# Three weight subtractions of the last attention head moved from VectorE to GpSimd

## The diff under test

The three calls that make the low parts leave VectorE's list in the last turn. GpSimd gets them at the end of its attention list, each with its wait for the high part. The product is told that pieces 0, 1 and 2 are made by GpSimd, so that TensorE waits for another semaphore for them. Piece 3 stays on VectorE, and so do all low parts elsewhere.

```diff
@@ att_dve
                     pt_out(dve, dve.tensor_copy, 1, s_ptd, i, n)
-                    if last and n in SPLIT_STEPS:
-                        out0.g.w_lo(dve, SPLIT_STEPS.index(n))
                     if n >= 1:
                         norm_out(i, n - 1)
@@ att_pool
             turns(pool, turn)
+            for n in range(len(SPLIT_STEPS)):
+                out0.g.w_lo(pool, n)
@@ OutProj
-            def __init__(self, tag, xt, w, hi_at, x_at, tile_pe=None, tile_act=None, x_ready=None):
+            def __init__(self, tag, xt, w, hi_at, x_at, tile_pe=None, tile_act=None, x_ready=None, on_pool=()):
...
-                self.g = TileProduct([w[0], w[1]], hi, xh, xl, self.s_take)
+                self.g = TileProduct([w[0], w[1]], hi, xh, xl, self.s_take, on_pool)
...
-        out0 = OutProj("out0", yt0, A["w_out_e"], (64, 72, 80, 16), (88, 96), yt_pe, yt_act)
+        out0 = OutProj("out0", yt0, A["w_out_e"], (64, 72, 80, 16), (88, 96), yt_pe, yt_act, on_pool=(0, 1, 2))
```

## The computation

```python
def causal_block_attention(q, k, v):          # 8 heads, blocks of 128 queries
    ...
        s = jnp.einsum('bqhd,bkhd->bhqk', q_blk, k).astype(jnp.float32) * scale
        s = jnp.where(key_idx[None, :] <= q_idx[:, None], s, NEG_INF)
        pr = jax.nn.softmax(s, axis=-1).astype(v.dtype)
        return jnp.einsum('bhqk,bkhd->bqhd', pr, v)
...
def conv_mla_mixer(...):
    ...
    y_b = causal_block_attention(q, k, v)
    return jnp.concatenate([y_a, y_b], axis=-1) @ w_out
```

## The kernel as it stood

| | |
|---|---|
| time, median of 3 runs | 2420.72 us (2420.03 to 2421.62) |
| the profiled execution's own time | 2415.92 us |
| its span | 2414.1 us |
| mean granted clock of TensorE | 0.976 |
| busy: TensorE, its weight loads | 2290.3 us (95%), 1843.1 us (76%) |
| busy: VectorE, ScalarE, GpSimd | 1584.3 us (66%), 1323.8 us (55%), 385.6 us (16%) |
| chain of work that ended last | TensorE 92%, VectorE 2%, ScalarE 2%, DMA 2%, issue 1% |

### Profiler output for the unedited kernel

How to read it: one execution, slowest core, us unless ns; L and a number is a source line. 1 busy time by engine, 2 the same in 40 slices (tenths; PEclk the granted TensorE clock), 3 DMA queues, 4 the chain that set the end, 5 groups by cost and what they waited for, 6 DMA issues and landing times.

```text
span 2414.1 us, 29990 instructions
## 1 busy us (share of the span) xinstructions
PE 2290.3 (95%) x10880; PEld 1843.1 (76%) x10880; DVE 1584.3 (66%) x1421; ACT 1323.8 (55%) x1368; POOL 385.6 (16%) x343
## 2 busy tenths in 40 slices
PE   6999999899999999999959999999999999999687
PEld 5778566678688888888848877887688888888576
DVE  6172334533698888888865423535798888888764
ACT  4311334432388778787843333222778778788633
POOL 1100111000112122121123101000112122121130
PEclk8999999989999999999979999999999999999889
DMA  4100202001699999999961322214899999999741
GB/s 181 52 23 6 77 9 103 1 18 44 236 395 385 384 385 390 390 383 383 382 273 58 124 86 80 72 44 157 336 387 385 389 384 385 384 382 382 288 159 78
DMA packets 148200, 546.76 MB, mean 226 GB/s; under 512 B 18816, under 2 KB 20608, under 8 KB 143776
## 3 DMA queue, kind: packets, MB, share of 16 engines
q1 hardware_dynamic: 126304, 499.60, 54.3%
q0 software_dynamic: 19520, 37.79, 4.1%
q10 hardware_dynamic: 2304, 8.39, 0.9%
HBM read 524.73 MB, written 54.53 MB: 240 GB/s over the span
## 4 chain that ended last, share of the span: by engine, by line
PE 92%; DVE 2%; ACT 2%; DMA 2%; issue 1%; POOL 0%; SPq 0%; ACTq 0%; DVEq 0%; POOLq 0%
PE banks L1650 14%; PE banks L1652 14%; PE banks L1651 14%; PE banks L2276 8%; PE banks L300 5%; PE banks L302 5%; PE banks L301 5%; PE banks L602 3%; PE banks L604 3%; PE banks L603 3%; PE banks L894 2%; PE banks L1629 2%; PE banks L931 2%; PE banks L1359 2%; PE banks L575 2%
## 5 line engine op out<-in xcount | busy, mean ns | idle before, releaser
L1616 DVE TENSOR_TENSOR m__lo<-ring,m__hi 128x2048 fp32r<-128x2048 f32 x384 | 862.6, 2287 | 118.7 <-ACT m__hi L1613 118.5
L1613 ACT ACTIVATE m__hi<-ring 128x2048 fp32r<-128x2048 f32 x384 | 721.2, 1911 | 95.5 <-PE banks L1652 90.0
L1650 PE MATMUL banks<-m__hi,m__xh 128*128 128x512 f32 x1024 | 405.1, 396 | 7.3 <-DVE m__xl L1769 5.6
L1652 PE MATMUL banks<-m__hi,m__xl 128*128 128x512 f32 x1024 | 400.0, 391 | 0.0
L1651 PE MATMUL banks<-m__lo,m__xh 128*128 128x512 f32 x1024 | 399.7, 390 | 0.0
L1650 PEld LDWEIGHTS banks<-m__hi,m__xh 128*128 128x128 f32 x1024 | 192.9, 188 | 46.7 <-DVE m__xl L1769 6.0
L1652 PEld LDWEIGHTS banks<-m__hi,m__xl 128*128 128x128 f32 x1024 | 192.6, 188 | 40.5
L1651 PEld LDWEIGHTS banks<-m__lo,m__xh 128*128 128x128 f32 x1024 | 192.9, 188 | 38.2
L1816 POOL DMA_INDIRECT y_dram<-m__y,idx_y x64 | 65.3, 1020 | 880.5 <-ACT m__y L1742 880.5
L1650 PE MATMUL banks<-m__hi,m__hh 128*128 128x512 f32 x496 | 193.1, 389 | 0.0
L1652 PE MATMUL banks<-m__hi,m__hl 128*128 128x512 f32 x496 | 193.0, 389 | 0.0
(11 more groups left out here) (306 smaller groups left out, 3908.3 us busy)
## 6 DMA issues: line engine op xcount, KB each, us to landing
ring<-w_gate SPq DMA_DIRECT2D x128, 1024.0 KB, 9.9
ring<-w_up SPq DMA_DIRECT2D x128, 1024.0 KB, 11.5
ring<-w_down SPq DMA_DIRECT2D x128, 1024.0 KB, 10.2
p_rows<-y_dram SPq DMA_DIRECT2D x16, 1024.0 KB, 8.2
ring<-w_in_o SPq DMA_DIRECT2D x16, 1024.0 KB, 5.9
xn_dram<-m_n_xn SPq DMA_DIRECT2D x16, 512.0 KB, 2.6
p_dram<-m_g_stage ACTq DMA_DIRECT2D x16, 512.0 KB, 3.3
ring<-w_ple_gate SPq DMA_DIRECT2D x8, 1024.0 KB, 9.9
```

The source lines that it names most:

```text
L1613: eng.activation(self.hi[:, slot, :], src, ACT.Copy).then_inc(self.s_hi.sem, 1)
L1616: eng.tensor_tensor(self.lo[:, slot, :], src, self.hi[:, slot, :].bitcast(F32), ALU.subtract)\
L1650: pe.matmul(o, xhk, wh_, start=st, stop=False)
L1652: ins = pe.matmul(o, xlk, wh_, start=False, stop=en)
```

## Measured

The kernel now needs 0.59% less time.

| | before | after |
|---|---|---|
| time, median | 2420.38 us (2419.43 to 2421.62, 4 runs) | 2405.40 us (2404.05 to 2407.00, 4 runs) |
| ratio after to before | | 0.9941, 95% interval 0.993 to 0.9953 |
| the profiled execution's own time | 2415.92 us | 2407.00 us |
| its span | 2414.1 us | 2405.1 us |
| mean granted clock of TensorE | 0.976 | 0.979 |

The kernel is faster by 15.0 us, 0.6%.

What follows compares the result with a forecast made beforehand. The prediction took the chain of waits through the last attention head as the bound: 7 us from earlier transposes plus 1.5 us of TensorE's clock make 8.5 us, so 2412.2 us, range 2408.5 to 2417.

Steps and rivals of the forecast that it cites:

- The exponential at 471.61 can then start when the high part is done: Last head, first piece: ScalarE's next exponential starts near 468.3 instead of 471.61, 3.3 us earlier.
- Behind the second piece little is added: Last head, second piece: TensorE was busy itself there, so little time is gained; no number given.
- the 3.9 us come back for the most part: Last head, third piece: the exponential's wait of 3.88 us on ScalarE is mostly regained.
- I put the transposes about 7 us earlier: End of the last head: TensorE's transposes at 490.06 come about 7 us earlier, the sum's first term.
- I count 1.5 us: TensorE's clock after its standstill, 490 to 501: worth up to 3 or 4 us, counted as 1.5 us.
- the pause ahead of the projection might put the low clock into the projection: Before the output projection: the remaining pause may move the low clock there, so the clock term is only 1.5 us.
- VectorE's small operations stand still while GpSimd subtracts: Strongest way to slower: each piece holds the loop 4.7, not 2.3 us; 2428 us; slower by over 0.2%: 0.04.
- The forecast's estimate of 4.7 us for a subtraction of 128x2048: GpSimd's low parts: 4.7 us for 2048 elements a row, third piece done near 485, before the projection needs it.

## Looking back

### Why the prediction was wrong in size

**What decided the outcome.** VectorE works through its list in order. In three steps of the last head it waited for ScalarE's high part, 1.6 to 2.4 us, and then subtracted, 2.3 us, before it took the row maximum that ScalarE's next exponential and then TensorE wait for. The kernel with the change but with wait and a subtraction of the same size put back on VectorE, while GpSimd still makes the low parts that are used, took 2420.0 us, ratio to the kernel before 1.0001 (0.9992 to 1.0011). That hold is therefore the whole cause of the 15.0 us, in two ways: directly, since the loop stands, and through TensorE's clock, which was granted low after TensorE's standstills. The change was forecast as faster by 8.5 us, 2412.2 us, range 2408.5 to 2417; it took 2405.4 us. The gain came in the way forecast, but both terms of the sum were too small: 7 us for the loop's standstill, where the traces show 8.7 to 9.8, and 1.5 us for the clock, where they show 2.2 to 4.1; and the sum was read from an execution 4.5 us faster than the median.

All offsets below are counted from the last exponential of 128x256, the last one ahead of the change. The kernel before was traced twice: the first trace, which the forecast used, is of an execution of 2415.9 us, the second of one of 2420.5 us, close to its median.

**"The exponential at 471.61 can then start when the high part is done": right.** It starts at 468.86, without idle time behind the high part, and 3.4 us earlier (8.56 us before, 5.11 us after).

**"Behind the second piece little is added": wrong.** TensorE was busy there, but at the low clock, and the row maximum did not wait for it but for VectorE's second subtraction:

```profile
475.45 2.29 DVE L267 TENSOR_TENSOR ring_lo<-ring,out_hi 128x2048 fp32r<-128x2048 f32 x1 [1.62 <-ACT out_hi L263]
...
478.05 0.95 DVE L990 TENSOR_REDUCE mix_rt<-banks 128x1 f32<-128x768 f32 x1
...
479.03 0.90 ACT L960 ACTIVATE mix_yt<-banks,mix_rt 128x768 f32<-128x768 f32 x1 [3.62 <-DVE mix_rt L990]
```

This exponential comes 6.35 us earlier after the change (15.98 us in both traces of before, 9.63 after), so 2.9 us were added.

**At the third piece "the 3.9 us come back for the most part": too much for the trace that was used.** The exponential of 128x1024 comes 8.7 us earlier (25.18 and 16.46 us), so this piece added 2.4 us; against the second trace (26.24) it added 3.4. After the change its row maximum waits 1.47 us for TensorE's scores.

**"I put the transposes about 7 us earlier": mis-sized.** It was 8.7 us against the first trace (27.01 and 18.30 us), and 9.8 us against the second (28.08).

**"I count 1.5 us" for the clock: this is the term that failed by the largest factor.** Between the last transposes and the projection's first matmul the time fell from 11.4 us in the first trace of before, and 12.2 in the second, to 7.9 us. With unread matmuls put into TensorE's standstills of the kernel before and everything else left, that stretch is 7.9 us too, so those 3.5 to 4.3 us are the clock's. (As a whole that kernel took 2416.7 us, with 0.998 to 1.0001 for its ratio to before: its unread matmuls also hold up the transposes behind them, by about 2 us.) The forecast set against them that the pause ahead of the projection might put the low clock into the projection. It does, but it had done so before as well: the slow matmuls at its start (0.6 us and more, 0.4 at the high level) are 7 in the first trace of before, 12 in the second, 13 after. That is 1.3 us given back against the first trace, and 0.2 against the second (154.80, 155.93 and 156.09 us from the projection's first matmul to the experts'). So the clock's term is 2.2 us against the first trace and 4.1 against the second.

**The sum was made on one execution and taken from another.** All terms were read from a traced execution of 2415.9 us and subtracted from a median of 2420.7. Of 44 timed runs of the kernel before that were taken with the experiments, 8 were at 2415.4 to 2415.9 us and all others at 2418.3 to 2421.9. The second trace has the same holds on VectorE and the low clock for longer, and so has that of the kernel with the hold put back (2420.1 us; last transposes at 27.79, the projection 11.89 us behind them). Against the second trace the arithmetic closes: 9.8 us up to the last transposes and 4.3 up to the projection, 14.1 us; 0.2 us are given back in the projection and 0.3 behind it, which leaves 13.6 us at the end of the span (2418.7 - 463.77 and 2405.1 - 463.75). The traced execution of after lies 1.6 us above its median, which makes up the rest of the 15.0 us. Against the first trace it is 8.7 + 3.5 = 12.2 us at the projection; 1.3 us given back in the projection and 1.2 behind it leave 9.7 us at the end. That is only 1.2 us over the forecast of 8.5, in part by luck, as the 1.2 us lost behind the projection belong to no term of the sum. So of the 6.5 us by which the forecast missed the medians, most is that the two traced executions lay 4.5 us under the median of before and 1.6 us over that of after.

**How much is hold, how much clock.** Up to the last transposes, the first trace of before gives 8.7 us; the second adds 1.1 us, as more of the work behind its first standstill ran at the low level (four transposes 1.12 us, six weighings 1.38, four scores 2.87, where the first trace has 0.66, 0.78 and 2.54, and the kernel after 0.66, 0.78 and 1.51). So some 8.7 us are the loop's standstill and up to 5.4 us the clock; the first still has some low clock in it, so the border isn't sharp. Of the hold, the wait alone, put back without the subtraction, costs 4.6 us at the last transposes (22.88 and 18.30 us). That kernel took 2414.8 us, 9.4 us more than the kernel after; in its trace the low clock was back between the last transposes and the projection (12.20 us, not 7.91).

**"VectorE's small operations stand still while GpSimd subtracts": did not happen.** GpSimd subtracts from 469.04 to 478.05 us; the row maxima that VectorE takes in that time lasted 0.82, 0.96 and 1.09 us (0.82, 0.95 and 1.09 before), the normalizations 0.28 us as before. With VectorE subtracting at the same time, VectorE's 128x2048 still took 2.29 us, and GpSimd's went from 4.53 to 6.63 us. The Trainium skill, "GPSIMD Engine Reference", section 1, Specifications, says that GpSimd shares its SBUF interfaces with VectorE and that they contend when VectorE's instruction has two SBUF inputs; that agrees with this run, where the cost fell on GpSimd alone. The Trainium skill, "GPSIMD Engine Reference", section 4.1, Engine selection, puts GpSimd at about twice VectorE's time for two inputs; here 4.53 us to 2.29. The forecast's estimate of 4.7 us for a subtraction of 128x2048, from a GpSimd operation of 64x1024 that took 2.34 us, held.

**On the clock,** the second trace of before shows 1.00 between 454 and 464, then standstills of 3.79 and 4.66 us of TensorE, with 0.86, 0.84 and 0.50 in the stretches around and behind them. The Trainium skill, "TensorE: Matmul & The Clock Gate", Part 1, What's actually happening, says: "the default state is throttled, and activity releases the throttle". By that, a standstill is paid a second time in the work behind it, and the 12.2 us that became 7.9 agree. The same part of the Trainium skill says that the number of slow matmuls at a kernel's start varies from run to run; at the projection's start it was 7 and 12 in two executions of one kernel.

### What to carry to other kernels

Side work put into an engine's list costs what stands behind it in the list: its wait and its own length, if the next entry is on the loop that the others wait for. Move it to an engine with no such entry, even if it takes twice as long there, as here, where it was still done 5.4 us before its reader needed it. Then ask what TensorE's clock was in the stretch: where a standstill is followed by work at the low level, price that work at the high level as well. And check, before a sum is taken from the median, whether the traced execution's own time is that of the median; where it isn't, as with 2415.9 and 2420.7 us here, some stretch of it is not typical.

### What else the runs showed of the hardware

- TensorE's standstills of 1.86 and 2.46 us, with only VectorE's wait put back, were followed by a granted clock of 0.84 and then 0.50, and that kernel's ten runs scatter by 14.6 us (2409.5 to 2424.1); the four of the kernel after scatter by 3 us.
- With one standstill filled, the low clock came behind the next one: in the kernel before with 15 unread matmuls in each of two standstills, one of 2.53 us that was left was followed by four matmuls that took 3.73 us and not 1.94. With 27, that standstill was 0.82 us, and the clock stayed at 1.00.
- Two subtractions of 128x2048 side by side, one on VectorE and one on GpSimd: VectorE's took 2.29 us as alone, GpSimd's 6.63 instead of 4.53.
- The same code far behind the change can run at another clock in another execution: layer 1's router stretch took 43.4 us in one, with 0.81 for its first 15 us, and 38.5 us in another, with 1.00.
